# Prompt chunks of a two-branch decoder layer: each pair of heads as two 64x64 matrices below each other instead of one block-diagonal 128x128 matrix

### What does this kernel compute?

```
def step(S, inp):                      # S: (B, 8 heads, 64, 64)
    rt, dt, kt, vt, kkt, at = inp
    sk = jnp.einsum('bhij,bhj->bhi', S, kkt)
    S = (S * dt[:, :, None, :] - sk[..., :, None] * (kkt * at)[..., None, :]
         + vt[..., :, None] * kt[..., None, :])
    return S, jnp.einsum('bhij,bhj->bhi', S, rt)
y = head_layernorm(y, ...) + bonus * v_h
```

### What does the change do?

Every product of a chunk is done head by head. A new helper by_head issues two matmuls instead of one: head 0 of the pair with weights on partitions 0 to 63 and output on partitions 0 to 63, head 1 with both on 64 to 127 (64x64 weights, 64 or 65 columns). A chunk has 240 matmuls, 120 such pairs. The operands are read where they lie (Xs, KHk, KHb, rp, vv, Ub, Hp), so stage `bd`, pool_P_U and half of pool_P_H are gone, and pool_P_mb is one copy of Cm to Cb. What took a 128x512 buffer takes 128x256: N and its transpose share one PSUM buffer, one mask multiplication and, in L, one copy; so do Ktk and Ktb (now Kt). AkT and the additions of T are 128x256. Vc is gone (Y uses Vst). NN, TT, AkT, Wb and Ub exist twice, by the parity of the chunk. Stage A has five parts now (AkT is a part of its own, standing where the part it was split from stood, next to it); otherwise the table names the same stages in the same order.

Waits that are new or other: PE's part A waits for the section's operands (PKHb; for part 4 rkv and Pc0) in place of `bd`; Y waits for Hb and for U's copy in place of Hbd and Ubd; DVE's H of chunk g waits for Y of g-1 in place of Hbd of g-2, its U for Y of g-2 in place of Ubd of g-1; POOL's first column of vv and DVE's rkv wait for Vst of two sections back; POOL's `mb` waits for num as well as den.

```diff
-    k.Xbd = two("Xbd", (128, 4, 128), BF16)
-    k.Kkbd, k.Kbbd, k.Vbd = (sb(n, (128, 4, 128), BF16) for n in ("Kkbd", "Kbbd", "Vbd"))
-    k.NN, k.TT, k.TTf = two("NN", (128, 2, 4, 128), BF16), two("TT", (128, 4, 128), BF16), two("TTf", (128, 4, 128), BF16)
-    k.AkT, k.Ain, k.Vst = sb("AkT", (128, 4, 128), BF16), two("Ain", (128, 2, 4, 64), BF16), two("Vst", (128, 4, 65), BF16)
-    k.Vc, k.Ktk, k.Ktb = (two(n, (128, 4, 128), BF16) for n in ("Vc", "Ktk", "Ktb"))
-    k.Wb, k.Ub, k.Ubd = sb("Wb", (128, 4, 65), BF16), sb("Ub", (128, 4, 65), BF16), sb("Ubd", (128, 4, 128), BF16)
-    k.Hm, k.Ht, k.Hp, k.Hbd = sb("Hm", (128, 4, 65)), sb("Ht", (128, 4, 65)), two("Hp", (128, 4, 65), BF16), two("Hbd", (128, 4, 128), BF16)
+    four = lambda n, shape: [two(f"{n}{q}_", shape, BF16) for q in range(2)]
+    k.NN, k.TT, k.TTf = four("NN", (128, 2, 4, 64)), four("TT", (128, 4, 64)), two("TTf", (128, 4, 64), BF16)
+    k.AkT, k.Ain, k.Vst, k.Kt = (two(n, shape, BF16) for n, shape in (
+        ("AkT", (128, 4, 64)), ("Ain", (128, 2, 4, 64)), ("Vst", (128, 4, 65)), ("Kt", (128, 2, 4, 64))))
+    k.Wb, k.Ub = two("Wb", (128, 4, 65), BF16), two("Ub", (128, 4, 65), BF16)
+    k.Hm, k.Ht, k.Hp = sb("Hm", (128, 4, 65)), sb("Ht", (128, 4, 65)), two("Hp", (128, 4, 65), BF16)
...
-    k.Cbd, k.nbd = sb("Cbd", (128, 4, 128), BF16), sb("nbd", (128, 4, 128), BF16)
+    k.Cb = sb("Cb", (128, 4, 65), BF16)
...
+def by_head(pe, out, lhsT, rhs, start=True, stop=True):
+
+    for e in range(2):
+        i = mm(pe, out(sl_(e)), lhsT(sl_(e)), rhs(sl_(e)), start=start, stop=stop)
+    return i
+
+
 def pe_P_A(k, g, part):
     pe, m, QA, QV, p, s, c = k.nc.tensor, k.m, k.QA, k.QV, g % 2, g // 4, g % 4
-    X, Kk, Kb, Vb = k.Xbd[p], k.Kkbd, k.Kbbd, k.Vbd
-    pe.wait_ge(*m.at("bd", g))
+    X, Kk, Kb, R, V_ = (t[s % 2][:, :, 64 * c:64 * c + 64] for t in (k.Xs, k.KHk, k.KHb, k.rp, k.vv))
+    ident = k.identb[:]
+    if c == 0:
+        if part < 4:
+            pe.wait_ge(*m.at("PKHb", s, 1))
...
     if part == 0:
-        pb = v4(QV.fill(pe, "NT", g))
+        pb = QV.fill(pe, "N", g).rearrange("p (a h t) -> p a h t", a=2, h=4)
         for hp in range(4):
-            i = mm(pe, pb[:, hp, :], Kb[:, hp, :], X[:, hp, :])
-        i.then_inc(QV.full, 1)
-        pb = v4(QV.fill(pe, "N", g))
-        for hp in range(4):
-            i = mm(pe, pb[:, hp, :], X[:, hp, :], Kb[:, hp, :])
+            by_head(pe, lambda r: pb[r, 0, hp, :], lambda r: Kb[r, hp, :], lambda r: X[r, hp, :])
+            i = by_head(pe, lambda r: pb[r, 1, hp, :], lambda r: X[r, hp, :], lambda r: Kb[r, hp, :])
...
         for hp in range(4):
-            i = mm(pe, pb[:, hp * 65:(hp + 1) * 65], Vb[:, hp, :], k.cen[:, 128:193])
+            i = by_head(pe, lambda r: pb[r, hp * 65:(hp + 1) * 65], lambda r: V_[r, hp, :], lambda r: k.cen[r, :])
         i.then_inc(QA.full, 1)
-        pb = v4(QA.fill(pe, "Vc", g))
-        for hp in range(4):
-            i = mm(pe, pb[:, hp, :], Vb[:, hp, :], k.cen[:, 0:128])
-        i.then_inc(QA.full, 1)
...
-    pb = v4(QA.fill(pe, "N2", g, l))
+    pb = QA.fill(pe, "N2", g, l).rearrange("p (a h t) -> p a h t", a=2, h=4)
     for hp in range(4):
-        i = mm(pe, pb[:, hp, :], cur[:, 0, hp, :], cur[:, 1, hp, :])
+        if l < 5:
+            by_head(pe, lambda r: pb[r, 0, hp, :], lambda r: cur[r, 1, hp, :], lambda r: cur[r, 0, hp, :])
+        i = by_head(pe, lambda r: pb[r, 1, hp, :], lambda r: cur[r, 0, hp, :], lambda r: cur[r, 1, hp, :])
...
-    pb = v4(QV.fill(pe, "TT", g, l))
+    pb = QV.fill(pe, "TT", g, l)[:, 0:256].rearrange("p (h t) -> p h t", h=4)
     for hp in range(4):
-        i = mm(pe, pb[:, hp, :], cur[:, 1, hp, :], k.TT[l % 2][:, hp, :])
+        i = by_head(pe, lambda r: pb[r, hp, :], lambda r: cur[r, 1, hp, :], lambda r: T[r, hp, :])
     i.then_inc(QV.full, 1)
...
     if g:
-        pe.wait_ge(*m.at("Hbd", g - 1))
-    pe.wait_ge(*m.at("Ubd", g))
+        pe.wait_ge(*m.at("Hb", g - 1))
+    pe.wait_ge(*QV.emptied("U", g))
     pb = QA.fill(pe, "Y", g)
     for hp in range(4):
-        o = pb[:, hp * 64:(hp + 1) * 64]
-        mm(pe, o, k.Hbd[p][:, hp, :], k.rp[s % 2][:, hp, 64 * c:64 * c + 64], start=True, stop=False)
-        mm(pe, o, k.Vc[p][:, hp, :], k.Ain[p][:, 0, hp, :], start=False, stop=False)
-        i = mm(pe, o, k.Ubd[:, hp, :], k.Ain[p][:, 1, hp, :], start=False, stop=True)
+        o = lambda r: pb[r, hp * 64:(hp + 1) * 64]
+        by_head(pe, o, lambda r: k.Hp[p][r, hp, 0:64], lambda r: R[r, hp, :], start=True, stop=False)
+        by_head(pe, o, lambda r: k.Vst[p][r, hp, 0:64], lambda r: k.Ain[p][r, 0, hp, :], start=False, stop=False)
+        i = by_head(pe, o, lambda r: k.Ub[p][r, hp, 0:64], lambda r: k.Ain[p][r, 1, hp, :], start=False, stop=True)
...
     for hp in range(4):
-        mm(pe, pb[:, hp, :], k.Cbd[:, hp, :], k.qs[:, hp, :], start=True, stop=False)
+        by_head(pe, lambda r: pb[r, hp, :], lambda r: k.Cb[r, hp, 0:64], lambda r: k.qs[r, hp, :], start=True, stop=False)
         for e in range(2):
             i = mm(pe, pb[sl_(e), hp, :], vx[:, m_, 2 * hp + e, 0:64], k.PTp[e][:, hp, :], start=False, stop=True)
```

On ACT, DVE and POOL:

```diff
         pb = QA.take(act)
-        act_f(act, k.Ktk[p][:], v4(pb), AF.Copy).then_inc(*A.frees(QA))
-        pb = QA.take(act)
-        act_f(act, k.Ktb[p][:], v4(pb), AF.Copy).then_inc(*A.frees(QA))
-    elif part == 3:
+        act_f(act, k.Kt[p][:].rearrange("p a h t -> p (a h t)"), pb, AF.Copy).then_inc(*A.frees(QA))
+    elif part == 4:
         pb = QA.take(act)
         act_f(act, k.Vst[p][:].rearrange("p h i -> p (h i)"), pb[:, 0:260], AF.Copy).then_inc(*A.frees(QA))
-        pb = QA.take(act)
-        act_f(act, k.Vc[p][:], v4(pb), AF.Copy).then_inc(*A.frees(QA))
...
         act.wait_ge(*QV.filled("TT", g, l - 1))
-    elif g:
-        act.wait_ge(*QV.filled("TT", g - 1, 6))
-    if l < 5:
-        pb = QA.take(act)
-        act_f(act, nxt[:, 0, :, :], v4(pb), AF.Copy).then_inc(*A.frees(QA))
+    elif g > 1:
+        act.wait_ge(*QV.filled("TT", g - 2, 6))
+    h = slice(0, 512) if l < 5 else slice(256, 512)
     pb = QA.take(act)
-    act_f(act, nxt[:, 1, :, :], v4(pb), AF.Copy).then_inc(*A.frees(QA))
+    act_f(act, nxt[:].rearrange("p a h t -> p (a h t)")[:, h], pb[:, h], AF.Copy).then_inc(*A.frees(QA))
...
     if part == 0:
-        pb = v4(QV.take(v))
-        tt(v, k.NN[0][:, 0, :, :], pb, mS, ALU.mult).then_inc(*V.frees(QV))
-        pb = v4(QV.take(v))
-        tt(v, k.NN[0][:, 1, :, :], pb, k.mL[:].unsqueeze(1).to_broadcast([128, 4, 128]), ALU.mult).then_inc(*V.frees(QV))
+        pb = QV.take(v).rearrange("p (a h t) -> p a h t", a=2, h=4)
+        masks = k.mSL[:].rearrange("p (a t) -> p a t", a=2)
+        tt(v, k.NN[p][0][:], pb, masks.unsqueeze(2).to_broadcast([128, 2, 4, 64]), ALU.mult).then_inc(*V.frees(QV))
...
-    v.wait_ge(*V.last)
-    pb = v4(QV.take(v))
-    dst = k.TTf[g % 2] if l == 6 else k.TT[(l - 1) % 2]
-    tt(v, dst[:], k.TT[l % 2][:], pb, ALU.add).then_inc(*V.frees(QV))
+    v, V, QV, T = k.nc.vector, k.V, k.QV, k.TT[g % 2]
+    v.wait_ge(*V.last)
+    pb = QV.take(v)[:, 0:256].rearrange("p (h t) -> p h t", h=4)
+    dst = k.TTf[g % 2] if l == 6 else T[(l - 1) % 2]
+    tt(v, dst[:], T[l % 2][:], pb, ALU.add).then_inc(*V.frees(QV))
 
 
 def dve_P_W(k, g):
...
-        v.wait_ge(*m.at("Ubd", g - 1))
-    cp(v, k.Ub[:].rearrange("p h i -> p (h i)"), pb[:, 0:260]).then_inc(*V.frees(QV))
+    if g > 1:
+        v.wait_ge(*k.QA.filled("Y", g - 2))
+    cp(v, k.Ub[g % 2][:].rearrange("p h i -> p (h i)"), pb[:, 0:260]).then_inc(*V.frees(QV))
...
-    if g > 1:
-        v.wait_ge(*m.at("Hbd", g - 2))
+    if g:
+        v.wait_ge(*k.QA.filled("Y", g - 1))
     tt(v, k.Hp[(g + 1) % 2][:], k.Ht[:], k.pLt[s % 2][:, :, c:c + 1].to_broadcast([128, 4, 65]), ALU.mult).then_inc(*V.put("Hb", g))
...
+    if x == 2 and s > 1:
+        g.wait_ge(*k.QA.filled("Vst", 4 * (s - 2) + 3))
...
-    if c == 0:
-        g.wait_ge(*m.at("PKHb", s, 1))
-        g.wait_ge(*QV.emptied("rkv", s, 1, 2))
-        g.wait_ge(*m.at("Pc0", s, 1, 2))
-    for src, dst in ((k.Xs, k.Xbd[p]), (k.KHb, k.Kbbd), (k.KHk, k.Kkbd), (k.vv, k.Vbd)):
-        i = pool_by_head(k, dst, src[s % 2][:, :, 64 * c:64 * c + 64])
...
-        g.wait_ge(*QA.filled("Y", g_ - 1))
-    pool_by_head(k, k.Ubd, k.Ub[:, :, 0:64]).then_inc(*G.put("Ubd", g_))
-
-
...
-    if g_:
-        g.wait_ge(*QA.filled("Y", g_ - 1))
-    pool_by_head(k, k.Hbd[p], k.Hp[p][:, :, 0:64]).then_inc(*G.put("Hbd", g_))
...
     g, m, G, QA, QV = k.nc.gpsimd, k.m, k.G, k.QA, k.QV
-    q = 2 * s + m_
     g.wait_ge(*QV.emptied("Cu", s, m_))
-    g.wait_ge(*QA.filled("den", s, m_))
-    pool_by_head(k, k.Cbd, k.Cm[:, :, 0:64])
-    pool_by_head(k, k.nbd, k.Cm[:, :, 64:65].to_broadcast([128, 4, 64])).then_inc(*G.put("Cb", q))
-
-
+    g.wait_ge(*QA.filled_last(("num", s, m_), ("den", s, m_)))
```

(49 more changed lines are left out.)

93 lines of the change are left out of this document (37 added, 56 removed).

### Where does the old version spend its time?

One profiled execution on the slowest core, in us unless ns is written; L12 is line 12 of the kernel. 1 busy time (PEld: TensorE's weight loads), 2 busy tenths in 40 slices (PEclk: granted clock), 3 DMA queues, 4 the chain that ended last, 5 costly groups with the idle time before them and its releaser, 6 DMA issues.

```text
span 1601.9 us, 38648 instructions; the slowest of 8 cores (1579.8 to 1601.9 us)
## 1 busy us (share of the span) xinstructions
PE 1218.0 (76%) x12424; PEld 1004.4 (63%) x12424; DVE 1112.6 (69%) x1931; ACT 872.9 (54%) x1761; POOL 461.6 (29%) x531
## 2 busy tenths in 40 slices
PE   7872655556428688798799789879879987977976
PEld 7872544444216567687578668768757866865855
DVE  0101344565335888888888888988888888888774
ACT  1000122112317688687786777768678677766652
POOL 0000122443000424423433333342343333334320
PEclk9995865656768899799899989989989989997979
DMA  8999537743345323454555455535554544553545
GB/s 209 222 189 134 162 42 107 120 93 106 75 149 192 126 80 100 131 161 153 172 148 182 148 164 164 185 120 161 159 178 146 183 144 143 163 166 104 166 132 176
DMA packets 134955, 234.59 MB, mean 146 GB/s; under 512 B 43018, under 2 KB 44491, under 8 KB 134204
## 3 DMA queue, kind: packets, MB, share of 16 engines
q1 hardware_dynamic: 130720, 210.68, 43.0%
q0 software_dynamic: 1152, 18.12, 8.4%
q10 hardware_dynamic: 2892, 3.31, 0.8%
HBM read 236.47 MB, written 31.85 MB: 168 GB/s over the span
## 4 chain that ended last, share of the span: by engine, by line
PE 49%; DVE 22%; issue 10%; DMA 7%; ACT 7%; POOL 2%; SPq 2%; DVEq 1%; ACTq 0%; POOLq 0%
PE pv L185 33%; PE pa L185 16%; DVE sb_acc L177 3%; DMA sb_stg<-wblk 3%; DMA sb_wf<-w_ada 2%; DVE sb_nd L167 2%; ACT L194 1%; SPq L1599 1%; DVE sb_xh L172 1%; DVE sb_xp L177 1%; DVE sb_yh L167 1%; DMA sb_wr<-wblk 1%; POOL sb_Vbd L167 1%; DVE sb_kap L177 1%; DMA sb_XY<-n 1%
## 5 line engine op out<-in xcount | busy, mean ns | idle before, releaser
L185 PE MATMUL pv<-sb_hTp,sb_wr 128*128 128x256 bf16 x2112 | 274.8, 288 | 24.9 <-DVE sb_Ain L167 23.4
L185 PEld LDWEIGHTS pv<-sb_hTp,sb_wr 128*128 128x128 bf16 x2112 | 210.5, 103 | 64.6 <-issue 30.9
L185 PE MATMUL pa<-sb_hTp,sb_wr 128*128 128x256 bf16 x1024 | 136.2, 292 | 0.0
L194 ACT ACTIVATE sb_NN<-pa 128x512 bf16<-128x512 f32 x186 | 107.1, 597 | 32.9 <-PE pa L185 32.7
L177 DVE SCALAR_TENSOR_TENSOR sb_acc<-sb_QKr,sb_pconv,sb_acc 128x256 f32<-128x256 f32 x192 | 110.3, 615 | 12.5 <-ACT sb_acc L194 2.6
L185 PEld LDWEIGHTS pa<-sb_hTp,sb_wr 128*128 128x128 bf16 x1024 | 104.6, 105 | 21.8 <-issue 4.1
L167 DVE TENSOR_TENSOR sb_TT<-sb_TT,pv 128x512 bf16<-128x512 bf16 x128 | 88.1, 688 | 32.0 <-PE pv L185 12.5
L167 POOL TENSOR_TENSOR sb_Ubd<-sb_Ub,sb_k_blocksel 128x512 bf16<-128x512 bf16 x32 | 33.4, 1043 | 255.3 <-DVE sb_Ub L181 168.5
L194 ACT ACT_TABLE_LOAD x64 | 82.1, 1283 | 31.3 <-PE pa L185 12.9
L185 PE MATMUL pv<-sb_sT,sb_wf 128*128 128x17 f32 x384 | 82.4, 375 | 5.6 <-DMA sb_wf<-w_ada 4.9
L185 PEld LDWEIGHTS pv<-sb_sT,sb_wf 128*128 128x128 f32 x384 | 82.3, 333 | 5.8 <-issue 5.8
(11 more groups left out here) (588 smaller groups left out, 3362.9 us busy)
## 6 DMA issues: line engine op xcount, KB each, us to landing
sb_wr<-wblk SPq DMA_DIRECT2D x272, 512.0 KB, 4.2
wblk<-wblk_in POOLq DMA_DIRECT2D x34, 512.0 KB, 11.8
sb_stg<-wblk SPq DMA_DIRECT2D x34, 512.0 KB, 7.1
sb_wf<-w_ada SPq DMA_DIRECT2D x24, 512.0 KB, 9.5
sb_xh<-xall SPq DMA_DIRECT2D x16, 512.0 KB, 5.3
sb_xp<-xall SPq DMA_DIRECT2D x16, 512.0 KB, 5.8
y<-sb_xp SPq DMA_DIRECT2D x16, 512.0 KB, 3.0
sb_HsR<-S SPq DMA_DIRECT2D x8, 256.0 KB, 16.6
```

The source lines that it names most:

```text
L185: return pe.matmul(out, lhsT=lhsT, rhs=rhs, start=start, stop=stop, skip_group_check=True)
L194: return act.activation(out=out, in_=in_, func=func, scale=scale, **kw)
```

### How long did it take before?

| | |
|---|---|
| time, median of 3 runs (lowest to highest) | 1603.38 us (1600.84 to 1609.51) |
| the profiled execution: its time, its span on the slowest core | 1602.97 us, 1601.9 us |
| spans of the eight cores | 1579.8 to 1601.9 us |
| busy on the slowest core | PE 76%, weight loads 63%, DVE 69%, ACT 54%, POOL 29% |
| granted TensorE clock, mean | 0.866 |
| DMA | 234.59 MB in packets, 146 GB/s |

### What was expected?

PE was taken to lead most of each 133 us period, DVE 41 us of it. DVE -2.5 and -5.4, Vbd -1.6 and PE +0.2 make -9.3 us a section, times 7.7 -72: 1530 us from 1602.97; range 1480 to 1616.

### What happened to the run time?

Faster: a run takes 4.6% less time than it did.

The changed kernel takes 1528.7 us at the median of 4 runs (1527.93 to 1537.1), the kernel before 1602.69 on the same chip (4 runs, 1600.84 to 1609.51). The ratio is 0.954, 95% interval 0.950 to 0.959: 4.6% faster, 74.0 us. The forecast was 1530.

The account below looks back on a forecast made before the run.

Parts of the forecast that it names:

- PE, pairs at 0.035 and changes of shape at 0.095: On PE, 64x64 pairs at 0.035 us save 6.1 us a section, 66 more shape changes cost 6.3: +0.2 net.
- rival of pairs that don't overlap: L, T and A groups where PE leads: pairs take 0.058 us, 11.0 us more a section, 1616 us; chance 0.11.
- DVE's widths, -2.5 us a chunk: Narrower T, AkT and identity operations and one mask of N fewer save DVE 2.5 us a chunk, 10 a section.
- POOL's slowdown, -5.4 in the stretch: From 890 to 931 us, where DVE leads: without POOL's block-diagonal copies sb_acc, sb_xh and sb_g run 5.4 us shorter.
- all of the 7.9 fits into the 11.5 us of idle PE in that stretch: From 890 to 931 us, DVE's savings of 2.5 and 5.4 us all come out of PE's idle time.
- Vbd's wait: One wait of PE per period for POOL's Vbd, 1.6 us, goes together with stage bd.
- rival of another wait: After DVE's stretch PE waits for ACT or weights instead; gain shrinks to a tenth, 1596 to 1603 us; chance 0.08.
- the case's fast end: Two thirds of PE's idle time and low-clock loss per period won, 16 us a section: 1480 us.
- more than the sum: The other 8 us of idle time per period, ACT's shorter chain in L and less low clock: 1490 us; chance 0.10.
- rival of a lower clock: From 810 to 890 us PE's clock falls from 0.98 to 0.81, +15.5 us a section: 1650 us; chance 0.05.
- The count of periods: The steady 1030 us from 520 to 1550 hold 7.7 periods of 133 us, the factor on the gain per section.
- What was to be seen: Signs of being right: sb_acc near 0.48 us, period 124, DVE 101 of it, PE busy within 2%, DVE waits cut two thirds.

### Why was the prediction right, and where its sum was not?

The total was right (1530 for 1528.7), but not by the terms of the sum alone: two misses of about 4 us a section cancel. That they are of one size is luck.

- **PE, pairs at 0.035 and changes of shape at 0.095: right.** A pair takes 0.033 us, a pass of mn 0.35 us where 0.34 stood, and a change of shape beside A 0.11. The net +0.2 us a section agrees with busy time times clock, 103.7 and 103.9 us. The rival of pairs that don't overlap (1616, and 1598 as an estimate by the figure of the Trainium skill's page TensorE: Matmul & The Clock Gate, section LDWEIGHTS) is out by the durations themselves.
- **DVE's widths, -2.5 us a chunk: right.** Measured 2.46; the guess of 270 ns for half of the identity's width was 24 low (294).
- **POOL's slowdown, -5.4 in the stretch: right in size, and the trace of before bears out its cause.** 6.0 us came. The sb_acc of that kernel fall into two groups: 472 to 486 ns without a block-diagonal copy beside it, 519 to 1259 with one. What the shorter instructions gave the kernel's time is argued; the run with the copies put back was not made. Over a whole period DVE lost 19.4 us, of which 9.8 are widths: about as much again, 9.6, came from the slowdown. About two thirds of that lie in DVE's stretch (9.0 - 2.5 = 6.5 us in the period shown), the rest where PE leads.
- **The step that failed: "all of the 7.9 fits into the 11.5 us of idle PE in that stretch".** With Vbd's wait the sum took 9.5 us a section out of PE's idle time, and 5.4 went. In the stretch itself DVE's work fell by 9.0 us, more than counted, and the time by 6.1 in the period shown, 7.1 in the mean of four. The 11.5 us were read as waits for DVE, but only 6.4 of the waits there were for DVE and 5.2 were for ACT, which had been counted at nothing as "a wait of PE only now and then". Over the seven periods PE waited 44.1 us for ACT before. In the stretch its share stayed (5.2, then 5.3). The rival of another wait was right in that ACT limits the gain and wrong in its size: a third of DVE's saving was lost in that period, not nine tenths of the gain.
- **The term left out of the sum: the clock.** It stood in the case's fast end and in "more than the sum", not in the forecast. The granted clock rose from 0.93 to 0.97 over the seven periods, with less idle time on PE before it, and PE's busy time fell by 4.4 us a period, about the 4.1 that the idle time fell short by (9.5 - 5.4). The rival of a lower clock was wrong in direction.
- **Vbd's wait, -1.6: right.** 10.4 us in seven waits are gone; no wait of PE for POOL is left.
- **The count of periods: slightly off.** Six of the seven periods take 133.1 to 135.2 us, the first only 107.2; the mean is 130.2, so that about 7.9 periods stood in the 1030 us, not 7.7. That is 2 us in the sum.
- **What was to be seen.** sb_acc near 0.48 throughout: yes, mean 481 ns. A period of 124 us, from 133: in the four periods of the table 123.8, from 133.9; over all seven 120.3, from 130.2. DVE's 101 us of a period: 95.4. PE's busy time within 2%: no, 3.9% less, by the clock. Waits for Ain fell by 87%, but all of those for DVE together by a half (68.4 to 34.5), not two thirds.

### What carries over to other kernels?

Look for instructions of one form whose durations fall into two groups, and at what runs beside the slow ones: here about half of what DVE gained came from instructions that nobody had touched, when work was taken off POOL, which had 2% of the chain. When the leading engine of a stretch is relieved, first split PE's idle time there by what it waits for, and book only the leading engine's part as time; of 9.0 us less work 6.1 came out here. And where PE runs at a lower clock behind its idle time, as in the group of 3.57 us, closing the idle time can pay a second time, outside the stretch where it is closed.
